# The maximum of a latent-attention score map, taken bank by bank

## The chip, the core and the metric

The kernel runs on one core of a Trainium2 chip. It is written for the five engines of the core by hand: each engine has its own program, and semaphores are the only order between them. TensorE (PE) makes the matmuls and writes them to PSUM; VectorE (DVE) and ScalarE (ACT) read PSUM; GpSimd (POOL) works between buffers in SBUF; SyncE (SP) issues most DMAs. The metric is the device time of one execution of the whole program in microseconds, the median of several executions.

## What is computed

The program is a trunk of two layers over 256 context tokens and 1024 latent tokens of width 1024. Each layer has a mixer of four head groups (differential attention, latent attention, gated linear attention, retention) and a SwiGLU feed-forward. The change touches the softmax of the attention groups, above all that of latent attention, whose four heads have one map each; a head of the differential group has two.

```python
def attend(q, k, v, map_w):
    s = jnp.einsum('bqhmd,bkhmd->bhmqk', q, k).astype(jnp.float32)
    p = jax.nn.softmax(s, axis=-1)
    w = jnp.einsum('bhmqk,mh->bhqk', p, map_w.astype(jnp.float32))
    return jnp.einsum('bhqk,bkhd->bqhd', w.astype(v.dtype), v)

# differential: two maps per head, weights 1 and -lam; latent: one map, weight 1
o_lat = blocked_attend(ql, jnp.concatenate([kc, kl], 1), jnp.concatenate([vc, vl], 1), map_w)
```

Latent queries attend to all 1280 tokens. In layer 0 the context queries also attend, to the 256 context tokens alone.

## The kernel before

The attention works on tiles of 128 queries. A tile has 12 score maps in 12 slots `m`: for head `h` slot 3h is the map of latent attention (`r = 0`), slots 3h+1 and 3h+2 are the two maps of differential attention (`r = 1, 2`). `att_loops` gives the loops: in layer 0 two tiles over 256 keys (`nk` = 2 blocks of 128), then eight tiles over 1280 keys (`nk == NT`); in layer 1 the eight tiles alone. `att_tiles` writes the first tile of each loop out and runs the others in a hardware loop (`Fori`), in which the value that a semaphore is waited for is computed in a register.

PSUM has eight banks of 512 fp32 columns. Maps alternate between banks 0 to 2 and banks 3 to 5, `at = 3 * (m % 2) * BANK`: 1280 scores fill two banks and half of the third. Banks 6 and 7 take transposed probabilities, and the free half of the third bank takes the value products.

In slot `m` the engines do the following, each in this order:

- PE (`attend` at L1304): wait until the exponential of map m-2 has been taken (`exp_done`), since it read the same banks; turn the output of an earlier head back if one is due (L1362); make the value products of an earlier head if they are due, in slots with `r = 2` (40 matmuls, L1355); the scores, three matmuls per map (L1327; the latent map is plain fp32, which the trace records as two passes per matmul), with one increment of `scored` on the last; then up to two groups of transposes of the probabilities of an earlier map (L1342), each group with an increment of `turned`.
- DVE (`attend` at L2437): keep the result of an earlier head in slots with `r = 1` (`keep_values`, L2458 and L2466); `greatest`: wait for `scored`, take the negated maximum over all columns in one reduction from PSUM (L2442) and increment `max_ready`; join the two differential maps of the head before in slots with `r = 1` (`join_maps`, L2448, L2450, L2454).
- ACT (`attend` at L1814): copy the transposed probabilities out of PSUM (L1834); wait for `max_ready`, take the exponential of the map with its row sum (`soften`, L1825); copy the value products (L1842).
- POOL stages the next tile's queries (L2724, L2751).

The maxima stand in `A_NM`, one column per map.

Of the kernel before, what the change touches and what calls it, by code (L numbers as in the profile page):

```python
# [11 lines left out]
ALU = mybir.AluOpType  # L12
ACT = mybir.ActivationFunctionType
AX = mybir.AxisListType

P = 128
BANK = 512
# [4 lines left out]
NT = N // P  # L22
CT = CTX // P
DEPTH = 2
NH = 4
# [59 lines left out]
def build(nc, t):  # L85

    ctx = ExitStack()
    with ctx:
# [5 lines left out]
        def sem(name):  # L94
            if name not in made:
                made[name] = ctx.enter_context(nc.semaphore(name))
            return made[name]
# [18 lines left out]
        def region(start, *dims, parts=P, dtype=F32):  # L116
            size = 1
            for d in dims:
                size *= d
            assert start + size <= ARENA  # L120
            key = (start, size, dtype is F32R)
            if key not in placed:
                name = f"{'part' if dtype is F32R else 'region'}_{start}_{size}"
                placed[key] = nc.alloc_sbuf_tensor_at(name, [P, size], dtype, offset=arena_at + 4 * start)
            a = placed[key][0:parts, :]
            if len(dims) == 2:
                a = a.rearrange("p (a b) -> p a b", a=dims[0])
            if len(dims) == 3:
                a = a.rearrange("p (a b c) -> p a b c", a=dims[0], b=dims[1])
            if len(dims) == 4:  # L130
                a = a.rearrange("p (a b c d) -> p a b c d", a=dims[0], b=dims[1], c=dims[2])
            return a
# [5 lines left out]
        psum = ctx.enter_context(nc.psum_tensor("psum", [P, 8 * BANK], F32))  # L138
# [204 lines left out]
        def take(*dims, parts=P):  # L343
            size = 1
            for d in dims:
                size *= d
            start = _at[0]
            _at[0] += -(-size // 8) * 8
            return region(start, *dims, parts=parts)
# [294 lines left out]
        A_PT = [[take(NT, P) for _ in range(2)], [region(R_QKD + (2 + j) * N, NT, P) for j in range(2)]]  # L644
        A_OT = take(P)
        A_NM, A_L, A_RL, A_SC, A_LR = take(MAPS), take(MAPS), take(OUTS), take(NH), take(NH)

        STACK = 3 * DK
# [28 lines left out]
        def att_pieces(nk):  # L678

            return PIECES if nk == NT else ((0, CT), None, None)  # L680
# [33 lines left out]
        class Att:  # L714
# [2 lines left out]

            def __init__(self, first, count, base, nk, steps):
                self.first, self.count, self.base, self.nk = first, count, base, nk
                self.pieces = att_pieces(nk)  # L720
                self.per = sum(p is not None for p in self.pieces)
                self.steps = steps
# [3 lines left out]

            def heads(self, i, h):
                return NH * (self.base + i) + h

            def step(self, i, q, p):  # L730
                return self.steps + self.per * (OUTS * i + q) + p
# [11 lines left out]
        def att_loops(l):  # L743

            out = []
            steps = 0 if l == 0 else (CT + (NT - CT) * len(PIECES)) * OUTS
            if l == 0:
                out.append(Att(0, CT, 0, CT, 0))
                steps = CT * OUTS
            out.append(Att(CT, NT - CT, NT if l else CT, NT, steps))  # L750
            return out
# [306 lines left out]
        def _(pe):  # L1058
# [245 lines left out]
            def attend(l):  # L1304
                for a in att_loops(l):
                    def scores(m, i, products, backs):
                        h, r = m // 3, m % 3
                        if m == 0:
                            pe.wait_ge(sem("qm_staged"), a.base + i + 1)
                        if m in (1, 7):  # L1310
                            pe.wait_ge(sem(f"qd_staged{m // 7}"), a.base + i + 1)
                        if begun(i) or m > 1 or a.base:
                            pe.wait_ge(sem("exp_done"), a.maps(i, m) - 1)
                        if a.base and not begun(i) and m == 0:
                            pe.wait_ge(sem("att_kept"), a.heads(0, 0))
                        if backs:
                            turn_back(m, *backs)
                        if products:
                            values(m, *products, False)
                        if r == 0:  # L1320
                            q, k = A_QM[:, h, :], region(R_KM, 4, N, parts=MQ)[:, h, :]
                        else:
                            c, j = (2 * h + r - 1) // NH, (2 * h + r - 1) % NH
                            q, k = Q_STACK[:, c, j, :], K_STACK[c][:, j, :]
                        for c, w in (spans(0) if a.nk == NT else [(0, CTX)]):
                            at = 3 * (m % 2) * BANK + c
                            last = mm(psum[:, at:at + w], q, k[:, c:c + w], start=True, stop=True)  # L1327
                        last.then_inc(sem("scored"), 1)

                    def turn(i, q, p):  # L1330
                        n = a.step(i, q, p)
                        h = q // 2
                        if p == 0 and q % 2 == 0:
                            pe.wait_ge(sem("exp_done"), a.maps(i, 3 * h) + 1)
                        if p == 0 and q % 2 == 1:
                            pe.wait_ge(sem("maps_joined"), a.heads(i, h) + 1)
                        if not isinstance(n, int) or n >= 2:
                            pe.wait_ge(sem("pt_kept"), n - 1)
                        src = (A_PD if q % 2 else A_PM)[h % 2]
                        first, end = a.pieces[p]  # L1340
                        for kt in range(first, end):
                            last = nc.tensor.transpose(bank(a.bank(q, p))[:, (kt - first) * P:(kt - first + 1) * P],  # L1342
                                                       src[:, kt * P:(kt + 1) * P], ident[:])
                        last.then_inc(sem("turned"), 1)

                    def values(m, i, h, after):
                        pe.wait_ge(sem("pt_kept"), a.step(i, 2 * h + 1, a.per - 1) + 1)
                        if after:
                            pe.wait_ge(sem("exp_done"), a.maps(a.count, 0))
                            pe.wait_ge(sem("att_kept"), a.heads(i, h - 1))  # L1350
                        at = (3 * (m % 2) + 2) * BANK + 2 * P
                        for kt in range(a.nk):
                            for w, src in ((1, R_VD), (0, R_VM)):
                                v = region(src, NT, 256)[:, kt, h * HD:(h + 1) * HD]
                                last = mm(psum[(1 - w) * HD:(2 - w) * HD, at:at + P], v, A_PT[h % 2][w][:, kt, :],  # L1355
                                          start=(kt == 0), stop=(kt == a.nk - 1), skip_group_check=True)
                        last.then_inc(sem("pv_made"), 1)

                    def turn_back(m, i, h):
                        pe.wait_ge(sem("ot_kept"), a.heads(i, h) + 1)  # L1360
                        at = (3 * (m % 2) + 2) * BANK + 2 * P
                        nc.tensor.transpose(psum[:, at:at + P], A_OT, ident[:]).then_inc(sem("turned_back"), 1)  # L1362

                    def slot(m, i, joins, turns, products, backs):
                        if i is not None:
                            scores(m, i, products, backs)
                        else:
                            if backs:
                                turn_back(m, *backs)
                            if products:  # L1370
                                values(m, *products, True)
                        for at in turns:
                            if a.has(at):
                                turn(*at)
                    att_tiles(a.count, pe, slot)
                handover("pe", pe)
# [651 lines left out]
        def _(dve):  # L2028
            v = nc.vector
# [406 lines left out]

            def attend(l):  # L2437
                for a in att_loops(l):
                    def greatest(m, i):
                        dve.wait_ge(sem("scored"), a.maps(i, m) + 1)  # L2440
                        at = 3 * (m % 2) * BANK
                        v.tensor_reduce(A_NM[:, m:m + 1], psum[:, at:at + a.nk * P], AX.X, ALU.max, negate=True  # L2442
                                        ).then_inc(sem("max_ready"), 1)
# [519 lines left out]
```

## Time and profile before

| | us |
|---|---|
| median of 3 runs | 3910.62 |
| lowest and highest run | 3904.16, 3914.04 |
| span of the profiled execution | 3921.3 |

The profile is of one execution. Its span is 10.7 us, or 0.3%, above the median of the runs. In the views an instruction stands with its start from the beginning of the span, the time it took, engine, line, operation, what it writes and reads, the number of such instructions in a row, and in brackets the idle time of the engine ahead of it with what ended it. Ends of matmuls are modelled. Engines in the rows are PE, DVE, ACT; "issue" is idle time with no releaser in the profile.

Attention over 1280 keys runs from about 658 to 966 us in layer 0 and from 2671 to about 2985 us in layer 1; the rest of the span is projections, the two recurrent groups, the output projection and the feed-forward.

### The profile page before, as it was taken

The page shows a single profiled execution, that of the slowest core. Times are in us where ns is not written, and L with a number is a line of the kernel's source. Part 1 is how long each engine was busy: PE and PEld are TensorE (multiplying, and loading weights), DVE is VectorE, ACT ScalarE, POOL GpSimd, SP SyncE. Part 2 cuts the span into 40 slices and gives each one's busy share as a digit, 9 for nine tenths or more (in the row PEclk, how much of TensorE's full clock was granted, in tenths as well). Part 3 has the DMA queues.
Part 4 walks back from the last instruction along what each step waited for, and adds up shares of the span by engine and source line. Part 5 has one row for each costly group of instructions (what it writes and reads, how often), then busy time and mean ns, then how long its engine had stood idle before and what let it go on. Part 6 is the DMA issues. An engine that isn't in the chain of part 4 may idle for free. (4 is left out here: it accounts for less than half of the span.)

```text
span 3921.3 us, 56051 instructions
## 1 busy us (share of the span) xinstructions
PE 3508.0 (89%) x20896; PEld 2934.8 (75%) x20896; DVE 1695.2 (43%) x2388; ACT 1599.8 (41%) x2617; POOL 520.3 (13%) x871
## 2 busy tenths in 40 slices
PE   6999886897499999999999999876985899999997
PEld 5878854776288878999999778855773678888886
DVE  4223144776543542553542324145775454324322
ACT  4232144776343432442532323146775343223222
POOL 0120053120201100100100121042221010000000
PEclk8999986999599999999999999988997999999999
DMA  6124441001522432533433414441003233234323
GB/s 210 50 80 126 121 124 50 6 8 43 212 76 97 128 97 96 159 120 123 156 122 108 104 60 142 119 126 46 5 8 140 86 115 99 88 100 140 96 90 107
DMA packets 225151, 390.59 MB, mean 100 GB/s; under 512 B 55728, under 2 KB 158576, under 8 KB 222320
## 3 DMA queue, kind: packets, MB, share of 16 engines
q1 hardware_dynamic: 208768, 331.61, 27.7%
q0 software_dynamic: 16240, 57.09, 3.9%
q8 instruction: 87, 1.43, 0.2%
q14 instruction: 56, 0.46, 0.0%
HBM read 327.10 MB, written 56.30 MB: 98 GB/s over the span
## 5 line engine op out<-in xcount | busy, mean ns | idle before, releaser
L1063 PE MATMUL psum<-part,part 128*128 128x512 f32 (+2 forms) x4304 | 1541.5, 358 | 67.3 <-DVE part L2104 58.2
L1064 PE MATMUL psum<-part,part 128*128 128x512 f32 (+2 forms) x4304 | 1513.1, 352 | 0.0
L1065 PE MATMUL psum<-part,part 128*128 128x512 f32 (+2 forms) x4304 | 1513.1, 352 | 0.0
L2104 DVE TENSOR_TENSOR part<-region,part 128x1024 fp32r<-128x1024 f32 (+4 forms) x466 | 568.7, 1222 | 1189.8 <-ACT part L1918 527.3
L1063 PEld LDWEIGHTS psum<-part,part 128*128 128x128 f32 x4304 | 820.2, 191 | 174.4 <-issue 83.2
L1064 PEld LDWEIGHTS psum<-part,part 128*128 128x128 f32 x4304 | 820.8, 191 | 86.8 <-issue 6.7
L1065 PEld LDWEIGHTS psum<-part,part 128*128 128x128 f32 x4304 | 819.7, 190 | 78.3
L1918 ACT CAST part<-region 128x1024 fp32r<-128x1024 f32 x220 | 231.0, 1050 | 449.0 <-PE psum L1065 429.2
L2442 DVE TENSOR_REDUCE region<-psum 128x1 f32<-128x1280 f32 (+1 forms) x216 | 295.3, 1370 | 162.0 <-PE psum L1327 162.0
L1825 ACT ACTIVATE region<-psum,region 128x1280 f32<-128x1280 f32 (+1 forms) x216 | 266.6, 1234 | 85.0 <-DVE region L2442 84.3
L1909 ACT CAST part<-region 128x1408 fp32r<-128x1408 f32 x80 | 109.8, 1373 | 378.0 <-DMA region<-in_ffn_out 252.2
L1834 ACT COPY region<-psum 128x512 f32<-128x512 f32 (+1 forms) x400 | 190.4, 510 | 107.8 <-PE psum L1342 99.3
L1355 PE MATMUL psum<-region,region 128*64 128x128 f32 x2624 | 165.5, 282 | 54.4 <-ACT region L1825 53.6
L1327 PE MATMUL psum<-region,region 96*128 96x512 f32 (+1 forms) x400 | 168.3, 558 | 43.4 <-POOL region L2751 42.1
L2826 POOL DMA_DIRECT2D region<-xdram x28 | 20.3, 728 | 1393.1 <-PE psum L1119 986.9
L1355 PEld LDWEIGHTS psum<-region,region 128*64 128x64 f32 x2624 | 147.1, 141 | 71.9 <-issue 64.6
L1342 PE MATMUL psum<-ident,region 128*128 128x128 f32 x1312 | 185.7, 279 | 3.0 <-DVE region L2454 2.4
L2724 POOL CAST part<-part 32x128 fp32r (+1 forms) x432 | 138.0, 319 | 357.9 <-PE psum L1327 278.4
L1342 PEld LDWEIGHTS psum<-ident,region 128*128 128x128 f32 x1312 | 155.5, 143 | 19.9 <-DVE region L2454 3.5
L1327 PEld LDWEIGHTS psum<-region,region 96*128 96x128 f32 x400 | 76.1, 206 | 112.0 <-issue 67.9
L1992 ACT CAST part<-region 128x512 fp32r<-128x512 f32 (+1 forms) x110 | 63.6, 578 | 210.8 <-DVE region L2625 210.8
L1327 PE MATMUL psum<-part,part 96*128 96x512 f32 (+1 forms) x400 | 120.0, 404 | 7.9 <-ACT region L1825 7.8
(218 smaller groups left out, 2963.2 us busy)
## 6 DMA issues: line engine op xcount, KB each, us to landing
region<-in_ffn_in SPq DMA_DIRECT2D x220, 512.0 KB, 3.6
region<-in_ffn_out SPq DMA_DIRECT2D x80, 704.0 KB, 4.0
region<-in_ada_w SPq DMA_DIRECT2D x14, 2048.0 KB, 13.2
region<-in_ada_w SPq DMA_DIRECT2D x40, 512.0 KB, 4.4
proj<-region SPq DMA_DIRECT2D x96, 128.0 KB, 3.0
region<-xdram POOLq DMA_DIRECT2D x20, 512.0 KB, 6.6
region<-proj SPq DMA_DIRECT2D x76, 128.0 KB, 3.0
region<-in_w_out SPq DMA_DIRECT2D x16, 512.0 KB, 3.7
```

The lines of the kernel that those rows point to most:

```text
L1063: mm(out, a[0], b[0], start=start, stop=False)
L1064: mm(out, a[0], b[1], start=False, stop=False)
L1065: return mm(out, a[1], b[0], start=False, stop=stop)
L1327: last = mm(psum[:, at:at + w], q, k[:, c:c + w], start=True, stop=True)
L1342: last = nc.tensor.transpose(bank(a.bank(q, p))[:, (kt - first) * P:(kt - first + 1) * P], src[:, kt * P:(kt + 1) * P], ident[:])
L1355: last = mm(psum[(1 - w) * HD:(2 - w) * HD, at:at + P], v, A_PT[h % 2][w][:, kt, :], start=(kt == 0), stop=(kt == a.nk - 1), skip_group_ch ...
L1825: activation(out[:, 0:a.nk * P], psum[:, at:at + a.nk * P], ACT.Exp, bias=A_NM[:, m:m + 1], accum_out=A_L[:, m:m + 1]).then_inc(sem("exp_d ...
L1834: nc.scalar.copy(A_PT[h % 2][q % 2][:, first:end, :].rearrange("p a b -> p (a b)"), bank(a.bank(q, p), (end - first) * P)).then_inc(sem("p ...
L1918: nc.scalar.copy(region_r(WF[half][1], KD * P), region(WF[half][0], KD * P)).then_inc(sem(f"wf_hi{half}"), 1)
L2104: return v.tensor_tensor(lo, x, hi.bitcast(F32), ALU.subtract)
L2442: v.tensor_reduce(A_NM[:, m:m + 1], psum[:, at:at + a.nk * P], AX.X, ALU.max, negate=True).then_inc(sem("max_ready"), 1)
L2724: nc.gpsimd.tensor_copy(Q_STACK[part * DK:(part + 1) * DK, c, j, :], src.bitcast(F32))
```

## The change

The maximum of the latent map (`m % 3 == 0`) over 1280 keys is taken in parts. PE increments a new semaphore, `mla_part`, on the matmul of the first and of the second bank of such a map, besides `scored` on the last. DVE reduces the first bank and the second bank when their increments have come, and the last 256 columns when `scored` has, into three columns of a new small buffer `A_MX`; it then drains and reduces the three to the negated maximum, which increments `max_ready`. The other maps and the attention over 256 keys are as they were. The method `parts` counts the increments of `mla_part` that came before head `h` of tile `i`.

```diff
         A_NM, A_L, A_RL, A_SC, A_LR = take(MAPS), take(MAPS), take(OUTS), take(NH), take(NH)
+        A_MX = take(3)
...
                 self.first, self.count, self.base, self.nk = first, count, base, nk
+                self.short = CT if base else 0
...
+            def parts(self, i, h):
+                return 2 * (NH * (self.base - self.short + i) + h)
...
                             last = mm(psum[:, at:at + w], q, k[:, c:c + w], start=True, stop=True)
+                            if r == 0 and c + w < a.nk * P:
+                                last.then_inc(sem("mla_part"), 1)
                         last.then_inc(sem("scored"), 1)
...
+                    def greatest_by_banks(m, i):
+
+                        at = 3 * (m % 2) * BANK
+                        for b in range(2):
+                            dve.wait_ge(sem("mla_part"), a.parts(i, m // 3) + b + 1)
+                            v.tensor_reduce(A_MX[:, b:b + 1], psum[:, at + b * BANK:at + (b + 1) * BANK], AX.X, ALU.max)
+                        dve.wait_ge(sem("scored"), a.maps(i, m) + 1)
+                        v.tensor_reduce(A_MX[:, 2:3], psum[:, at + 2 * BANK:at + a.nk * P], AX.X, ALU.max)
+                        dve.drain()
+                        v.tensor_reduce(A_NM[:, m:m + 1], A_MX, AX.X, ALU.max, negate=True).then_inc(sem("max_ready"), 1)
+
                     def greatest(m, i):
+                        if m % 3 == 0 and a.nk == NT:
+                            return greatest_by_banks(m, i)
                         dve.wait_ge(sem("scored"), a.maps(i, m) + 1)
```

```order
L2454 SCALAR_TENSOR_TENSOR region_1280_121<-region_1280_123,region_4_132,region_1280_121 128x1280
L2440 REGISTER_ALU
L2442 TENSOR_REDUCE region_12_129<-psum 128x1 [waits scored]
L2440 REGISTER_ALU
L2442 TENSOR_REDUCE region_12_129<-psum 128x1 [waits scored]
L2458 RECIPROCAL region_8_131<-region_12_130 128x2
```

In the changed kernel the same place on DVE reads as follows (the lines have moved by 20; `region_3_134` is `A_MX`, `region_12_129` is `A_NM`):

```order
L2474 SCALAR_TENSOR_TENSOR region_1280_121<-region_1280_123,region_4_132,region_1280_121 128x1280
L2460 REGISTER_ALU
L2462 TENSOR_REDUCE region_12_129<-psum 128x1 [waits scored]
L2450 ISA
L2451 TENSOR_REDUCE region_3_134<-psum 128x1 [waits mla_part]
L2450 REGISTER_ALU
L2451 TENSOR_REDUCE region_3_134<-psum 128x1 [waits mla_part]
L2452 REGISTER_ALU
L2453 TENSOR_REDUCE region_3_134<-psum 128x1 [waits scored]
L2455 TENSOR_REDUCE region_12_129<-region_3_134 128x1
L2478 RECIPROCAL region_8_131<-region_12_130 128x2
```

One reduction with one wait has become four, of which the first three wait, each with a sequencer step ahead of it. Nothing else changes its place, and on PE no instruction is added: the increments ride on the matmuls.

## Rows read from the trace of the kernel before

**Rows 1.** The page: span, busy time of each engine, granted clock in 40 slices.
```profile
span 3921.3 us, 56051 instructions
...
PE 3508.0 (89%) x20896; PEld 2934.8 (75%) x20896; DVE 1695.2 (43%) x2388; ACT 1599.8 (41%) x2617; POOL 520.3 (13%) x871
...
PEclk8999986999599999999999999988997999999999
```

**Rows 2.** Waits (total us, times, longest), 616 to 1000 us, then 2600 to 2975.
```profile
PE psum L1355 <- ACT region L1825: 27.0, 30, 1.0
...
PE psum L1355 <- ACT region L1825: 26.6, 30, 1.0
```

**Rows 3.** Timeline of PE, one head of the loop in layer 0.
```profile
783.11 2.40 PE L1355 MATMUL psum<-region,region 128*64 128x128 f32 x40 [0.95 <-ACT region L1825]
...
786.13 0.82 PE L1342 MATMUL psum<-ident,region 128*128 128x128 f32 x6
786.79 2.31 PE L1327 MATMUL psum<-region,region 96*128 96x512 f32 x6
...
790.39 1.04 PE L1342 MATMUL psum<-ident,region 128*128 128x128 f32 x8
792.29 2.40 PE L1355 MATMUL psum<-region,region 128*64 128x128 f32 x40 [0.87 <-ACT region L1825]
```

**Rows 4.** Timeline of DVE, the same head.
```profile
783.88 0.22 DVE L2450 SCALAR_TENSOR_TENSOR region<-region,neg_lam,region 128x1 f32<-128x1 f32 x1
784.17 1.55 DVE L2454 SCALAR_TENSOR_TENSOR region<-region,region,region 128x1280 f32<-128x1280 f32 x1
786.33 1.49 DVE L2442 TENSOR_REDUCE region<-psum 128x1 f32<-128x1280 f32 x1 [0.61 <-PE psum L1327]
789.14 1.49 DVE L2442 TENSOR_REDUCE region<-psum 128x1 f32<-128x1280 f32 x1 [1.32 <-PE psum L1327]
790.55 0.16 DVE L2458 RECIPROCAL region<-region 128x2 f32<-128x2 f32 x1
791.05 0.48 DVE L2466 TENSOR_SCALAR region<-psum,region 128x64 f32 x2 [0.35 <-issue]
791.45 1.48 DVE L2442 TENSOR_REDUCE region<-psum 128x1 f32<-128x1280 f32 x1
```

**Rows 5.** Timeline of ACT, the same head.
```profile
789.58 0.86 ACT L1834 COPY region<-psum 128x512 f32<-128x512 f32 x2
790.75 1.33 ACT L1825 ACTIVATE region<-psum,region 128x1280 f32<-128x1280 f32 x1 [0.31 <-DVE region L2442]
791.97 0.19 ACT L1825 ACTIVATION_READ_ACCUMULATOR region<-psum,region 128x1 f32 x1
792.06 1.06 ACT L1834 COPY region<-psum 128x512 f32<-128x512 f32 x2
793.04 1.33 ACT L1825 ACTIVATE region<-psum,region 128x1280 f32<-128x1280 f32 x1
```

**Rows 6.** Timeline of PE, narrow windows: the two passes of bank 0, of bank 1.
```profile
786.79 1.02 PE L1327 MATMUL psum<-region,region 96*128 96x512 f32 x2
...
787.65 1.02 PE L1327 MATMUL psum<-region,region 96*128 96x512 f32 x2
```

**Rows 7.** Groups by form on DVE: count, then busy us and mean ns of one.
```profile
L2442 DVE TENSOR_REDUCE region<-psum 128x1 f32<-128x1280 f32 x192 | 285.3, 1488 | 143.5 <-PE psum L1327 143.5
...
L2458 DVE RECIPROCAL region<-region 128x2 f32<-128x2 f32 x72 | 11.2, 155 | 0.0
...
L2442 DVE TENSOR_REDUCE region<-psum 128x1 f32<-128x256 f32 x24 | 10.0, 422 | 18.5 <-PE psum L1327 18.5
```

**Rows 8.** Timeline of PE, start of the attention over 1280 keys in layer 0.
```profile
657.65 4.61 PE L1327 MATMUL psum<-region,region 96*128 96x512 f32 x6 [0.66 <-DVE region L2466]
...
665.29 1.09 PE L1327 MATMUL psum<-part,part 96*128 96x512 f32 x3 [2.38 <-ACT region L1825]
...
674.36 0.85 PE L1327 MATMUL psum<-part,part 96*128 96x512 f32 x3 [0.96 <-ACT region L1825]
```

## The prediction

> **What bounds the kernel now.** I read the page first, then the waits of TensorE (PE), then one period of the attention loop on three engines, in order of time. The page [rows 1] has PE at 89% of a span of 3921.3 us, with VectorE (DVE) and ScalarE (ACT) at 43% and 41%. These are averages over many stages. Only the attention over all 1280 keys is touched, so what counts there is which wait ends last. The matmul of the value products (L1355) waits for the exponential (L1825) 30 times in layer 0, 27.0 us in all, and 30 times in layer 1, 26.6 us [rows 2]. That is nearly all that L1355 ever waits, and it is once per head: 28 times in the rolled loop of 7 tiles, twice in the tile written out ahead of it.
>
> One head of the loop repeats every 9.18 us: the value products start at 783.11 and again at 792.29 [rows 3]. I call the three score maps of a head r0 (latent attention, plain fp32), r1 and r2 (the two differential maps). From 783.11 PE runs without a gap worth naming until the r0 scores end at 786.79 + 2.31 = 789.10, that is 5.99 us. Then the chain leaves PE. DVE starts the maximum 0.04 later, at 789.14, and takes 1.49 to 790.63 [rows 4]. ACT starts the exponential 0.12 later, at 790.75, and its accumulator read ends at 791.97 + 0.19 = 792.16 [rows 5], 1.41 us. PE starts again 0.13 later. The sum 5.99 + 0.04 + 1.49 + 0.12 + 1.41 + 0.13 is 9.18, the period. So the loop PE, DVE, ACT, PE through map r0 sets the time, and the 1.49 us of the maximum lie bare in it. PE's own work beside that chain (the transposes, the r1 scores) leaves it 0.87 us idle per head.
>
> **The change part by part.**
>
> *The maximum in pieces.* PE signals r0's bank 0 and bank 1 as they end, which is after their second pass: 786.79 + 1.02 = 787.81 and 787.65 + 1.02 = 788.67 [rows 6]. The last quarter bank ends at 789.10 as before. A reduction takes 422 ns over 256 columns and 1488 over 1280 [rows 7], so 1.04 ns a column and about 690 ns over 512. DVE is busy with r2's maximum until 786.33 + 1.49 = 787.82 [rows 4]. Then: bank 0 from 787.85 to 788.54; bank 1 has to wait for PE and runs from 788.71 to 789.40; the last piece, 0.42, ends between 789.73 (if it overlaps its predecessor by 0.09, as the reciprocal at 790.55 does with the maximum that ends at 790.63) and 789.82. The drain and the reduction of three numbers have no row. The nearest are a reciprocal of two numbers, 155 ns [rows 7], and an operation on one number with a pointer operand, 0.22 (783.88 [rows 4]); across a drain with no register work behind it the next operation starts 0.07 after the last (783.88 + 0.22 to 784.17 [rows 4]). I take 0.08 + 0.16, the reciprocal being nearest in size, and at most 0.08 + 0.22. The maximum is then ready between 789.97 and 790.12, and with the 0.12 of the hand-over ACT could start at 790.09 to 790.24, instead of 790.75.
>
> *What is late next.* ACT is not free then. It copies turned probabilities from 789.58 for 0.86, to 790.44 [rows 5]. That copy waits for the first four transposes that PE makes right behind the r0 scores, so it moves with PE and not with the maximum. Behind the other two copies ACT starts the r1 exponential 0.08 before their recorded end (793.04 against 792.06 + 1.06) [rows 5]. So the r0 exponential can start at 790.36, which is **0.39 us** earlier than 790.75, and the 0.12 to 0.27 us that DVE gains beyond that buy nothing. If the overlap is lost the gain is 0.31. It may also be larger than 0.08, since the start at 793.04 is at the same time 0.11 behind the end of r1's maximum (791.45 + 1.48), as a hand-over from DVE is; I allow 0.43 for that, an estimate. The new period is 9.18 - 0.39 = 8.79.
>
> *DVE's added work* per head is 0.69 + 0.69 + 0.42 + 0.16 - 1.49 = 0.47 us of busy time and a drain. It lies where DVE waited 1.32 us for r0's scores [rows 4], so it delays nothing that is due. Behind the new waits are queued, in order, the last r0 piece, the keeping of the head's values (L2466) and r1's maximum. L2466 waits for the r1 scores too, behind which PE turns to transposes at 790.39 [rows 3]; by then the pieces are done, and it should start some 0.2 earlier than its 791.05, and r1's maximum with it. The join of the two differential maps ends now at 784.17 + 1.55 = 785.72, 2.61 us after the value products' start [rows 4]. PE wants it at its third transpose behind r2's scores, 786.13 + 0.22, or 3.24 after. With the value products 0.39 earlier and r1's maximum only 0.2 earlier the join ends 2.8 after; even if r1's maximum does not move it is 3.0 plus 0.13. It stays hidden, by 0.1 at the least.
>
> *PE's added increments*, two per r0 map, and the register work of the waits on DVE: PE already signals after every fourth transpose, and its eight transposes with two increments take 1.04, its six with two take 0.82 [rows 3], 0.11 for each further one in both. I cost an increment at nothing.
> The Trainium skill speaks against this: its page "TensorE: Matmul & The Clock Gate", section "The cost: per-tile semaphore tail", has increments serialize at 26.3 ns each. By that figure, as an estimate, the two would lengthen PE's part of the loop by 0.05 us a head and the gain would be about 3 us smaller; the 1.04 and 0.82 above show no such cost here.
>
> *How often.* 28 waits in the loop of each layer, 56 x 0.39 = 21.8 us. The two in each tile written out wait for constants, not registers, with shorter hand-overs; I take the lower 0.31 for each of the four, 1.2 us. The start of each layer's attention runs at the lower clock level (the r0 scores take 4.61 there, and 2.31 in the loop [rows 3, 8]). PE waits 2.38 and 0.96 us for the exponential, and once for the join. There the tail of the maximum shrinks from 0.04 + 1.49 to 0.04 + 0.42 + 0.08 + 0.16, by 0.83, twice in a row; the join behind r1's maximum takes some of that back. Following the five waits by hand I get 1.0 to 1.6 us, and take 1.3 for each layer, 2.6. Layer 1 runs the same program there. The attention over 256 keys is not changed, and the last three heads of each layer have no scores to wait for. The end of attention releases the next stage on all engines, and its loads are issued only then, so the gain is passed on. The granted clock is 0.9 or more of full speed in the slices of the loop (slices 8 to 10 and 29 to 30 of PEclk [rows 1]), that is the 2.4 GHz level, with no further level to gain.
>
> *Sum*: 21.8 + 1.2 + 2.6 = **25.6 us**. The profiled span of 3921.3 becomes 3895.7. The median of the runs is 3910.62, 0.3% below the profiled span; the same 25.6 off it give **3885 us**, 0.65% faster. About 0.3%, or 12 us, is what a measurement of this kernel can tell from no change.
>
> **The rivals.**
>
> *Every piece pays for its wait: slower.* In the loop wait values sit in registers. Between the reciprocal and L2466 (a drain, two register steps and two waits) DVE stands still for 0.35 us with everything ready [rows 4]. If that is paid before each of the four instructions, bank 0 runs 788.17 to 788.86, bank 1 to 789.90, the last piece to 790.67, the final one to 791.17 and the exponential starts at 791.29, 0.54 late: 56 x 0.54 = 30 us, less the 2.6 of the start, so about 3938 us. It decides from where the maximum is ready after 790.63: from 787.82 that is 2.81, the four pieces are 1.96, so from gaps of 0.21 each on the kernel is slower. Against it: in the trace the 0.35 stands behind a drain, where nothing can be fetched ahead. Before the first three pieces there is no drain, and before the fourth no register step. The maximum at 789.14 has a register step ahead of it and still starts 0.04 after the scores. 10%.
>
> *The same in part.* With gaps of 0.15 each the last piece ends at 790.07, the final one at 790.38, the exponential starts at 790.50: 0.25 a head, 56 x 0.25 + 3 = 17 us, 3894. Between gaps of 0.1 and 0.2 the gain runs from 24 us down to 5. 13%.
> The Trainium skill's page "VectorE: DVE Perf Modes", section "The DRAIN you can't avoid", would have the next operation begin only when the pipe has emptied, and advises fewer operations. The trace does not bear that out in full (790.55 lies before 790.63); by the rule the last piece would end at 789.82, the end of my range for it, which changes nothing as the copies end later.
>
> *The join becomes the bound.* If L2466 starts later than now, say by the 0.1 that covers it plus 0.2, the join reaches PE 0.2 after it is wanted and half of the gain goes: 56 x 0.2 + 4 = 15 us, 3896. Nothing in the queue makes L2466 later. 4%.
>
> *It does nothing.* If ACT's copies start later, or the trace's releaser is only nominally the maximum, the exponential starts at 790.75 as before: 3910. Against it: ACT is idle for 0.31 ahead of it, put down to the maximum, which ends just 0.12 before. 7%.
>
> **How the numbers follow.** The forecast, a gain of 20 to 30 us, has 66%: 60 x 0.31 + 2 to 60 x 0.43 + 4. The two partial cases, 17%, lie between 3887 and 3908; no change 7%; slower 10%. For 8 in 10 I need the forecast and most of the partial cases, with 3 us for the scatter of the runs: 3878 to 3902. Faster by over 0.3%: 66 + 17, less 3 for the partial gains under 12 us, 80%. Within: 7 + 3, 10%. Slower: 10%.
>
> **What the changed kernel's profile would show.** The period of a head 8.79 instead of 9.18; L1355's wait for L1825 about 0.5 instead of 0.9; the exponential of r0 with no wait for DVE, right at the end of the copies; reductions of 128x512 at 0.69, the last piece ending 0.6 to 0.7 after the scores; the waits of 2.38 and 0.96 at the start shorter by 0.8. I am wrong if the gaps between the pieces are above 0.1, if L1342 begins to wait for the join (L2454's line), or if PE's scores take longer than 2.31.

## The result and the profile after

The changed kernel takes 3883.51 us in the median of 4 runs (3877.97 to 3889.11), the kernel before 3912.09 in the median of its 4. The ratio is 0.9934, with a 95% interval of 0.992 to 0.9949, so it is 28.6 us faster by the medians (20 to 31 us by the interval), where 25.6 were forecast. A second comparison on one chip (below, `again`) gives 3882.76 against 3911.8 and the same ratio.

The page of the changed kernel has the span and busy times that answer to [rows 1].

```profile
span 3876.1 us, 56419 instructions
...
PE 3487.4 (90%) x20896; PEld 2920.0 (75%) x20896; DVE 1720.1 (44%) x2580; ACT 1596.9 (41%) x2617; POOL 518.6 (13%) x871
...
PEclk9999986999699999999999999978997999999999
```

DVE has 192 instructions more, three for each of the 64 latent maps, and is 25 us longer busy; the kernel is faster all the same. The spans of the two profiles differ by 45.2 us, more than the medians do, and the next section but one takes that apart.

One head of the loop on PE (start, time taken, in brackets the idle time before) answers to [rows 3]:

```profile
782.55 2.40 PE L1362 MATMUL psum<-region,region 128*64 128x128 f32 x40 [0.47 <-ACT region L1832]
784.88 0.86 PE L1332 MATMUL psum<-part,part 96*128 96x512 f32 x3
785.58 0.82 PE L1349 MATMUL psum<-ident,region 128*128 128x128 f32 x6
786.24 2.31 PE L1332 MATMUL psum<-region,region 96*128 96x512 f32 x6
...
791.34 1.42 PE L1362 MATMUL psum<-region,region 128*64 128x128 f32 x22 [0.47 <-ACT region L1832]
```

The value products start at 782.55 and again at 791.34: a period of 8.79, as forecast, against 9.18. PE's wait for the exponential is 0.47, where it was 0.87, and the r0 scores still take 2.31 with the two increments in them.

The same head on DVE answers to [rows 4]:

```profile
785.78 1.49 DVE L2462 TENSOR_REDUCE region<-psum 128x1 f32<-128x1280 f32 x1 [0.48 <-PE psum L1332]
787.30 0.69 DVE L2451 TENSOR_REDUCE region<-psum 128x1 f32<-128x512 f32 x1
788.16 0.69 DVE L2451 TENSOR_REDUCE region<-psum 128x1 f32<-128x512 f32 x1 [0.17 <-PE psum L1332]
788.77 0.41 DVE L2453 TENSOR_REDUCE region<-psum 128x1 f32<-128x256 f32 x1
789.26 0.16 DVE L2455 TENSOR_REDUCE region<-region 128x1 f32<-128x3 f32 x1
789.33 0.15 DVE L2478 RECIPROCAL region<-region 128x2 f32<-128x2 f32 x1
790.26 0.48 DVE L2486 TENSOR_SCALAR region<-psum,region 128x64 f32 x2 [0.77 <-PE psum L1332]
790.65 1.48 DVE L2462 TENSOR_REDUCE region<-psum 128x1 f32<-128x1280 f32 x1
```

The r0 scores end at 786.24 + 2.31 = 788.55. Bank 0 is reduced behind r2's maximum, bank 1 waits 0.17 for PE, the last piece overlaps bank 1's by 0.08, and the final reduction starts 0.08 after it and ends at 789.42, 0.87 after the scores. Before it was 1.53.

ACT, the same head, answers to [rows 5]:

```profile
788.71 0.26 ACT L1849 COPY region<-psum 128x128 f32<-128x128 f32 x1
789.03 0.86 ACT L1841 COPY region<-psum 128x512 f32<-128x512 f32 x2
789.77 1.34 ACT L1832 ACTIVATE region<-psum,region 128x1280 f32<-128x1280 f32 x1
791.00 0.21 ACT L1832 ACTIVATION_READ_ACCUMULATOR region<-psum,region 128x1 f32 x1
791.09 1.08 ACT L1841 COPY region<-psum 128x512 f32<-128x512 f32 x2
```

The maximum was there at 789.42, but the exponential starts at 789.77, with no wait for DVE, 0.12 before the recorded end of the copies (789.89). It could have started at 789.42 + 0.12 = 789.54 if the maximum had been the last thing missing. So 0.23 us of what DVE gained bought nothing.

The waits of PE for the exponential in layer 0 answer to [rows 2], 27.0 us there:

```profile
PE psum L1362 <- ACT region L1832: 14.7, 30, 0.6
```

### The profile page after: what moved, and what is told of

The parts are those of the page before. It is cut to its first block and busy times, and to the rows that moved or that the text cites. A ratio compares the mean times of both kernels' runs of the same rounds, so it can differ in the third digit from the quotient of the medians.

```text
span 3876.1 us, 56419 instructions
## 1 busy us (share of the span) xinstructions
PE 3487.4 (90%) x20896; PEld 2920.0 (75%) x20896; DVE 1720.1 (44%) x2580; ACT 1596.9 (41%) x2617; POOL 518.6 (13%) x871
## 5 line engine op out<-in xcount | busy, mean ns | idle before, releaser
L2462 DVE TENSOR_REDUCE region<-psum 128x1 f32<-128x1280 f32 (+1 forms) x152 | 200.2, 1318 | 52.1 <-PE psum L1332 52.1
L1625 ACT COPY region<-psum 128x256 f32<-128x256 f32 x48 | 17.9, 373 | 261.7 <-PE psum L1070 261.6
```

## The experiments

Two sets of four kernels, each set on one chip beside the kernel before. The first column of times is the median; the period is the mean of 29 heads between the first value products and those of 948.53 in layer 0 of the kernel before and their like in the others; "start" runs from the first full-length scores to the first value products, in layer 0 and in layer 1.

| kernel | median us | before, same chip | ratio (95%) | period us | start us |
|---|---|---|---|---|---|
| before (profile) | | | | 9.19 | 24.5, 27.4 |
| changed (profile) | 3883.51 | 3912.09 | 0.9934 (0.992 to 0.9949) | 8.78 | 22.5, 22.8 |
| again | 3882.76 | 3911.8 | 0.9934 (0.9921 to 0.9947) | 8.77 | 23.3, 23.2 |
| marks_only | 3908.42 | 3911.8 | 0.9996 (0.9986 to 1.0005) | 9.19 | 24.4, 24.7 |
| pieces_late | 3930.36 | 3911.8 | 1.0055 (1.0042 to 1.0069) | 9.55 | 25.6, 27.7 |
| dve_keeps | 3866.11 | 3911.8 | 0.9891 (0.9876 to 0.9906) | 8.55 | 22.8, 22.8 |
| two_pieces | 3895.99 | 3907.55 | 0.9972 (0.9962 to 0.9983) | 9.06 | 23.5, 23.7 |
| pad | 3881.63 | 3907.55 | 0.9938 (0.9923 to 0.9953) | 8.78 | 23.1, 23.3 |
| loop_only | 3883.11 | 3907.55 | 0.9935 (0.9922 to 0.9949) | 8.79 | 24.5, 24.5 |
| r2_too | 3877.82 | 3907.55 | 0.9929 (0.9914 to 0.9944) | 8.78 | 23.3, 22.7 |

**again**: the changed kernel, no edit.

> The changed kernel once more. Theory A (a head of the attention loop takes as long as PE's work up to the end of the r0 scores, then ACT's two copies and the r0 exponential: 8.79 us against 9.18, with the maximum ready some 0.2 us before ACT is): a period of 8.79 in both layers, 0.39 x 58 heads = 23 us from the loop, 3 to 7 us from the two starts, so 3882 to 3888. Theory B (part of the 28.6 us between the medians is the scatter of stages that the change does not touch, which differ by some 13 us between the two profiles): the loop again 23 us faster, but the total differs from 28 by several us.

The mean period is 8.77 in both layers and the ratio is the first one to four digits. The scatter that theory B speaks of is in single profiles, not in the medians.

**marks_only**: the increments alone, in the kernel before.

```diff
                             last = mm(psum[:, at:at + w], q, k[:, c:c + w], start=True, stop=True)
+                            if r == 0 and c + w < a.nk * P:
+                                last.then_inc(sem("mla_part"), 1)
                         last.then_inc(sem("scored"), 1)
```

> The kernel before with the two added increments on PE's r0 matmuls and nothing else; nobody waits for them. Theory A, an increment costs PE nothing: a period of 9.18, the time of before, 3912 plus or minus 3. Rival, increments serialize at some 26 ns each (the Trainium skill, TensorE: Matmul & The Clock Gate, The cost: per-tile semaphore tail): r0's six matmul passes take 2.36 instead of 2.31, the period is 9.23, the time 3 us more.

PE in this kernel, the scores of r0 and the value products on both sides:

```profile
783.94 2.40 PE L1357 MATMUL psum<-region,region 128*64 128x128 f32 x40 [0.87 <-ACT region L1827]
...
787.62 2.31 PE L1327 MATMUL psum<-region,region 96*128 96x512 f32 x6
...
793.12 2.40 PE L1357 MATMUL psum<-region,region 128*64 128x128 f32 x40 [0.87 <-ACT region L1827]
```

The scores take 2.31 and the period is 9.18, to a hundredth that of before, and the upper end of the interval, 1.0005, is 2 us, less than the 3 of the rival. The increments cost nothing that these rows can show.
The Trainium skill's page "TensorE: Matmul & The Clock Gate", section "The cost: per-tile semaphore tail", gives its 26.3 ns per increment for the tail behind a group of packed tiles of which each increments a semaphore. This trace neither confirms nor contradicts it for such a group; for matmuls in a row with increments 0.86 us apart it shows no such cost.

**pieces_late**: all the work of the pieces, without the early start.

```diff
+                        dve.wait_ge(sem("scored"), a.maps(i, m) + 1)
                         for b in range(2):
-                            dve.wait_ge(sem("mla_part"), a.parts(i, m // 3) + b + 1)
                             v.tensor_reduce(A_MX[:, b:b + 1], psum[:, at + b * BANK:at + (b + 1) * BANK], AX.X, ALU.max)
-                        dve.wait_ge(sem("scored"), a.maps(i, m) + 1)
                         v.tensor_reduce(A_MX[:, 2:3], psum[:, at + 2 * BANK:at + a.nk * P], AX.X, ALU.max)
```

> The changed kernel, but the three pieces of the r0 maximum are reduced only when the whole map is there; two increments fewer on PE. Theory A (the gain is in the early start, pieces cost what their rows say): after the scores 0.04 + 0.60 + 0.61 + 0.41 + 0.08 + 0.16 = 1.90 us in place of 1.53, so a period of 9.18 + 0.37 = 9.55 and 22 us slower than before, 3934. Rival, smaller reductions are in themselves as fast or the maximum is not what is waited for: no slower than before, 3912 or less.

```profile
789.63 1.29 DVE L2451 TENSOR_REDUCE region<-psum 128x1 f32<-128x512 f32 x2 [1.32 <-PE psum L1332]
790.84 0.42 DVE L2452 TENSOR_REDUCE region<-psum 128x1 f32<-128x256 f32 x1
791.33 0.16 DVE L2454 TENSOR_REDUCE region<-region 128x1 f32<-128x3 f32 x1
...
791.60 1.33 ACT L1832 ACTIVATE region<-psum,region 128x1280 f32<-128x1280 f32 x1 [0.67 <-DVE region L2454]
```

In these rows of DVE and ACT the chain lasts from 789.63, which is 0.04 after the scores, to 791.49: 1.86 us. ACT waits 0.67 for its last reduction. The period is 9.55 and the kernel is 18.6 us slower than before (22 were expected). So the pieces as such cost 0.37 us a head. The early start takes the maximum's end from 1.90 us after the scores to 0.87, and the period from 9.55 to 8.78: the whole gain, and more, is the overlap with TensorE.

**two_pieces**: one reduction of 1024 columns, then 256.

```diff
-                        for b in range(2):
-                            dve.wait_ge(sem("mla_part"), a.parts(i, m // 3) + b + 1)
-                            v.tensor_reduce(A_MX[:, b:b + 1], psum[:, at + b * BANK:at + (b + 1) * BANK], AX.X, ALU.max)
+                        dve.wait_ge(sem("mla_part"), a.parts(i, m // 3) + 2)
+                        v.tensor_reduce(A_MX[:, 0:1], psum[:, at:at + 2 * BANK], AX.X, ALU.max)
```

(and the same for the columns of `A_MX` behind it)

> The changed kernel with two pieces in place of three: banks 0 and 1 in one reduction of 1024 columns when the second increment has come, then the last 256. Theory A: after the scores 1.22 - 0.39 for the large piece, 0.33, 0.08 and 0.16, so the maximum is ready 1.40 after the scores and the exponential starts at 1.52, where the copies would let it start at 1.22 and the kernel before starts it at 1.65: the maximum binds again, a period of 9.09 and some 5 to 8 us faster than before, 3904 to 3907. Rival, any early start is enough, since ACT's copies bind: 8.79 and 3883.

ACT waits for the maximum again, between the copies and the exponential:

```profile
788.76 0.86 ACT L1841 COPY region<-psum 128x512 f32<-128x512 f32 x2
789.79 1.33 ACT L1832 ACTIVATE region<-psum,region 128x1280 f32<-128x1280 f32 x1 [0.17 <-DVE region L2454]
```

The period is 9.06, with 9.09 expected, and the gain 11.6 us by the medians, more than the 5 to 8 I wrote: that sum had left out the start of the layers, which is about 1 us shorter here too in each. The loop's 0.12 x 58 = 7 and the two starts make 9; the rest is within the interval, which runs from 7 to 15 us. A map read in pieces is worth something only as far as the last waiting piece is short.

**pad**: two useless operations in the chain of the maximum.

```diff
+                        for c in range(2):
+                            v.tensor_copy(A_MX[:, 3 + c:4 + c], eps[:])
                         dve.drain()
```

(`A_MX` is made wider to hold them; the final reduction still reads its first three columns)

> The changed kernel with two useless copies of one number on DVE between the last piece and the drain, some 0.15 to 0.2 us more in the chain of the maximum. Theory A: the maximum is ready 0.23 us before ACT's copies let the exponential start, so the added time disappears in that: 8.79 and 3883. Theory C, the maximum ends last: a period longer by all of it, 8.95 or more, and 9 us or more slower than the changed kernel.

```profile
783.15 0.69 DVE L2451 TENSOR_REDUCE region<-psum 128x1 f32<-128x512 f32 x1 [0.17 <-PE psum L1332]
783.75 0.42 DVE L2453 TENSOR_REDUCE region<-psum 128x1 f32<-128x256 f32 x1
784.09 0.21 DVE L2455 COPY region<-eps 128x1 f32<-128x1 f32 x2
784.37 0.16 DVE L2457 TENSOR_REDUCE region<-region 128x1 f32<-128x3 f32 x1
```

The final reduction now starts 1.22 after bank 1's instead of 1.10, so 0.12 later (I had expected 0.15 to 0.2). The period stays 8.78 and the time with it. The maximum is not what ends last in the changed kernel. Between this (0.12 more, no loss) and `two_pieces` lies the point at which it would be. There the final reduction ends 789.67 - 788.28 = 1.39 after the scores, 0.52 later than in the changed kernel, and 0.28 of it is lost: 0.24 was free, against the 0.23 read from the changed kernel.

**dve_keeps**: the test of what ends last in its place. ACT is relieved of the second of the two copies, 256 columns, which DVE makes behind the maximum.

```diff
+                    def keep_turned(i, q, p):
+                        dve.wait_ge(sem("turned"), a.step(i, q, p) + 1)
+                        first, end = a.pieces[p]
+                        v.tensor_copy(A_PT[q // 2 % 2][1][:, first:end, :].rearrange("p a b -> p (a b)"),
+                                      bank(a.bank(q, p), (end - first) * P)).then_inc(sem("pt_low"), 1)
...
                         if i is not None:
                             greatest(m, i)
+                        for at in turns:
+                            if a.has(at) and a.by_dve(*at[1:]):
+                                keep_turned(*at)
```

(`by_dve` is `nk == NT and q % 2 == 1 and p == 2`; ACT leaves these out, and PE waits for `pt_low` where it waited for the same copy by `pt_kept`)

> The changed kernel, and in the slot of r0 DVE, behind the maximum, copies the second, 256 columns wide group of transposes in place of ACT, with a semaphore of its own. Theory A (ACT's two copies, 0.86 us, hold the r0 exponential up): the exponential waits only for the first copy and for the maximum (ready 0.87 after the scores, plus 0.12), so it starts 0.23 earlier; a period of 8.56, 58 x 0.23 = 13 us faster than the changed kernel, about 3871. Rival C, the maximum itself is what ends last: no change, 8.79 and 3884. Rival D, DVE's added copy delays the join of the differential maps, which PE now gets 0.4 us before it wants it: PE waits for the join, a period of 8.7 or more.

```profile
793.54 0.59 ACT L1870 COPY region<-psum 128x512 f32<-128x512 f32 x1 [0.34 <-PE psum L1376]
794.07 1.33 ACT L1861 ACTIVATE region<-psum,region 128x1280 f32<-128x1280 f32 x1
```

There is one copy ahead of the exponential, and the mean period in layer 0 is 8.55, where 8.56 was expected; in layer 1 it is 8.59. The kernel takes 3866.11, 45.7 us less than the kernel before on the same chip and 16.7 less than the changed kernel there: the fastest of all. That settles theory A: in the changed kernel ACT's copies ended last. The copy here waits 0.34 for PE's transposes, so it moves with PE, as the prediction had it. In the changed kernel this is less plain, since ACT's work ahead of the copies ends at 788.71 + 0.26 = 788.97, only 0.06 before they start.

That the mean is so near to 8.56 is partly luck. Two heads of the loop on PE:

```profile
778.30 2.40 PE L1391 MATMUL psum<-region,region 128*64 128x128 f32 x40 [0.16 <-ACT region L1861]
...
781.32 0.88 PE L1376 MATMUL psum<-ident,region 128*128 128x128 f32 x6
782.04 2.31 PE L1351 MATMUL psum<-region,region 96*128 96x512 f32 x6
...
786.80 2.40 PE L1391 MATMUL psum<-region,region 128*64 128x128 f32 x40 [0.19 <-ACT region L1861]
...
789.82 0.89 PE L1376 MATMUL psum<-ident,region 128*128 128x128 f32 x6
790.66 2.41 PE L1351 MATMUL psum<-region,region 96*128 96x512 f32 x6
```

The first of these heads repeats after 8.50, the second after 8.74 (the next value products start at 795.54). The four heads of a tile in layer 0 take some 8.47, 8.50, 8.75 and 8.55. The shortest is 0.31 below the changed kernel, more than the 0.23 that was expected: besides the exponential's earlier start it loses its 0.03 of longer duration, and PE follows it by 0.06 in place of 0.13, for which the trace gives no reason. On the other side PE's own part has grown: the six transposes take 0.84 to 1.01 (0.82 in the changed kernel), and in the third head the r0 scores start 3.86 after the value products (3.69 there) and take 2.41. The join that these transposes read now ends after they have begun (on DVE at 788.38 + 1.55 = 789.93, the transposes start at 789.82), so rival D fits the longer transposes, though the profile's list names no wait for the join in the rolled loop of layer 0 (the four that it has for this layer, 2.6 us, lie ahead of the loop); what holds up the scores of the third head stays open. DVE is busy for 86% of the time from 692 to 940 us, where the changed kernel has 81%, and PE for 97%, where it has 94%.

**loop_only**: pieces in the rolled loop alone.

```diff
-                        if m % 3 == 0 and a.nk == NT:
+                        if m % 3 == 0 and a.nk == NT and begun(i):
```

> The changed kernel, but the pieces are taken only in the rolled loop; in the first tile of each layer the maximum is one reduction as before. It splits the 28.6 us between loop and start. Theory A: 8.79 in the loop; the part from the first scores to the first value products is 24.5 us and more again, not 22.8, and two heads have 9.03 instead of 8.70, so 4 to 5 us slower than the changed kernel, 3887. Theory B (the start gave nothing or its gain is scatter of the clock): the same time as the changed kernel, 3883.

The loop has its 8.79, the starts have 24.5 in both layers, as in the kernel before in layer 0, and the first period is 9.04 and not 8.70. In the profile the start is thus worth 1.2 to 2.0 us per layer and 0.3 for the head behind it. The medians, 3883.11 against `pad`'s 3881.63 on the same chip, can't show it: a difference of 3 us is less than the intervals, which reach some 6 us to either side. The 4 to 5 us I expected came from the 27.4 of the kernel before in layer 1; see below.

**r2_too**: the maximum of r2 by banks as well.

```diff
-                            if r == 0 and c + w < a.nk * P:
+                            if r != 1 and c + w < a.nk * P:
...
-                        if m % 3 == 0 and a.nk == NT:
+                        if m % 3 != 1 and a.nk == NT:
```

(with a second `A_MX`, and four increments a head in `parts`)

> The changed kernel with the r2 map, too, taken by banks. Its banks end 0.22 us apart and not 0.86. Theory A: r2's exponential starts where it does now within 0.1 us, and ACT's copies wait for the transposes behind r0 in any case: 8.79 and 3883 plus or minus 3. Rival, what comes earlier on ACT also counts and every map is worth splitting: a shorter period, 3875 or less. Rival, the more so many pieces: DVE is now late for r0's first bank, a longer one.

```profile
784.68 1.29 DVE L2452 TENSOR_REDUCE region<-psum 128x1 f32<-128x512 f32 x2
785.89 0.42 DVE L2454 TENSOR_REDUCE region<-psum 128x1 f32<-128x256 f32 x1
786.38 0.16 DVE L2456 TENSOR_REDUCE region<-region 128x1 f32<-128x3 f32 x1
786.61 1.49 DVE L2452 TENSOR_REDUCE region<-psum 128x1 f32<-128x512 f32 x2
```

r2's two banks are reduced without a gap, since PE makes them faster than DVE reads them, and r2's maximum is ready at 786.54, 1.54 after its scores (784.15 + 0.85), as late as the single reduction was (1.53). The first piece starts 0.32 before the scores end, where the single reduction started 0.04 after, and this 0.36 is as much as the pieces cost (0.37 in `pieces_late`). The period is 8.78. The median of 3877.82 lies 2 us below the 3880 to 3886 that I wrote, but its interval and those of `pad` and `loop_only` lie over each other, and no stretch of the loop is shorter.

## Why the prediction was right

*What bounds the kernel.* Right. The loop PE, DVE, ACT, PE through map r0 was the bound: shortening DVE's part of it by 0.66 shortened the period by 0.39 to 0.40, and lengthening it by 0.37 (`pieces_late`) lengthened the period by 0.37.

*The maximum in pieces.* Right to 0.02. The piece of 512 columns takes 691 ns by the group of 128 (690 forecast), the final one 156 (160), the drain's step is 0.08, and the last piece overlaps the one ahead of it. The rival in which every piece pays for its wait is wrong: a step of the sequencer stands ahead of each of the first three pieces, and still bank 0 follows r2's maximum at 0.03, bank 1 starts 0.04 after PE has made it, and the last piece overlaps it.

*What is late next.* Right, and it was the step that made the number: reading only the 1.49 of the maximum would have given 0.66 a head, 37 us in the loop. The exponential starts 0.12 before the copies' end and not 0.08, and 0.03 of that goes back into its own time: from its start to the end of the accumulator read it takes 1.44 (789.77 to 791.21) instead of 1.41. So the start comes 0.43 earlier against the scores' end, which was the upper estimate, and the period 0.39 to 0.40 shorter. The hit to a hundredth is in part luck, two small errors against each other. `pad` and `dve_keeps` show the copies as the new end from both sides.

*DVE's added work.* Right: L2486 starts 0.77 after the reciprocal ahead of it, waiting for the r1 scores, and the join stays hidden in the loop.

*PE's increments.* Right at nothing (`marks_only`), but the reason given was none: the eight transposes in 1.04 and the six in 0.82 hold two increments each, so their difference, 0.11 for a transpose, says nothing of what an increment costs.

*How often.* The loop gave 266.39 - 254.69 = 11.70 us in layer 0 (682.14 to 948.53 before, 677.23 to 931.92 after) and 11.69 in layer 1, 23.4 together. These are 29 periods in each layer; of the 21.8 + 1.2 of the forecast 22.4 belong to them, since the first written-out wait of each layer falls into the start. The starts gave 24.49 - 22.54 = 1.95 and 27.36 - 22.75 = 4.61, where the forecast has 1.3 + 0.31 = 1.6 each. Of the waits there, the one of 2.38 became 1.20, more than the 0.8 that was forecast, but that of 0.96 only 0.88, and one of 0.31 ahead of the second r0 scores grew to 0.99; the sign "both shorter by 0.8" did not come. The 4.61 is partly a matter of the single profile of before. There the third r0 map of layer 1 ran at the lower clock level:

```profile
2691.05 4.47 PE L1327 MATMUL psum<-region,region 96*128 96x512 f32 x6
```

In the other profiles that map took 2.31, but for `pieces_late` with 3.97. In `marks_only` and `loop_only`, which have the old start, the start of layer 1 lasted 24.7 and 24.5. Against those the changed kernel's 22.8 and `again`'s 23.2 are 1.3 to 1.9 less. So a start is worth 1.2 to 2.0 us, around the 1.6 of the forecast, and the loops and starts together 26 to 27 of the 28.6. The 1 or 2 us left over are less than the interval.

*The 45 us between the profiles.* 23.4 lie in the loops, 6.6 in the starts, 1.7 at the end of layer 1's attention, where in the profile of before the last value products but one took 4.07 instead of 2.40, at the lower clock level, and 13.6 outside of attention: 3.0 ahead of it, 8.5 between the two, 2.1 behind.

```profile
2973.08 4.07 PE L1355 MATMUL psum<-region,region 128*64 128x128 f32 x40
```

The stretch between the two attentions, from the last value products of layer 0 to the first scores of layer 1, took 1708.3 us in the profile of before and 1697.1 to 1700.2 in the nine others, whether or not they had the change. `marks_only`, which computes in the order of before, has a span of 3897.8, 23.5 below that of before with the same period. So these 13.6 are in the main scatter between executions, and comparing two profiles alone would have overstated the change by more than half.

## What to carry to other kernels

When an engine's step lies bare in a loop, first write down what else the next engine has in hand at that time: the gain ends where that work ends, here after 0.39 of 0.66 us, and the next edit belongs there (`dve_keeps`, another 16.7 us). Reading a result in pieces while it is made pays only as far as the earlier start is worth more than the pieces cost, here 0.37 us, and what comes behind the last of the data (0.87 us here) stays in any case. For the fp32 scores, made at 0.86 us a bank and read at 0.69, the earlier start was worth more; for r2's, made faster than they are read, it was 0.36, as much as the cost (`r2_too`). Count the gain in periods of the loop, since two single profiles can differ by more than the change is worth.

## What was not expected of the hardware

A reduction of three numbers and one of two take the same 0.15 to 0.16 us, and a useless copy in the chain costs only 0.06 each, since the recorded times of small operations of DVE in a row overlap (two copies take 0.21 together). On ACT, an exponential that starts with nothing to wait for is recorded 0.12 before the end of the copy ahead of it and takes 0.03 longer from its start to the end of its accumulator read, so of the 0.12 some 0.09 are real.
